# A mixture of 64 experts in units of four 32-slot tiles, with the weight ring kept by expert

### What does this kernel compute?

```python
gates = jnp.einsum('tk,tke->te', w, jax.nn.one_hot(idx, N_EXPERTS, dtype=jnp.float32))
def expert_block(args):
    xb, gb = args
    h = jax.nn.silu(jnp.einsum('td,edf->tef', xb, w_gate)) * jnp.einsum('td,edf->tef', xb, w_up)
    return jnp.einsum('tef,efd->td', h * gb[..., None].astype(h.dtype), w_down)
routed = lax.map(expert_block, (xt.reshape(-1, MOE_BLOCK, D),
                                gates.reshape(-1, MOE_BLOCK, N_EXPERTS)))
shared = (jax.nn.silu(xt @ ws_gate) * (xt @ ws_up)) @ ws_down
return (routed.reshape(T, D) + shared).reshape(B, S, D)
```

### What was edited?

Each pass over the experts is now a unit of four tiles of 32 slots. A unit holds two experts (2 and 2 tiles, or 3 and 1) or three (2, 1 and 1), in the order of `SHAPE_OF`; there are 24 such units for 62 experts and then overflow passes of two experts (at least one, which takes the last two). The four fullest of the experts that are not fixed get 96 slots, and the 32 least full get 32. The ring has four slots of one expert each, and the weights for gate and up come as one transfer of 2 MB. After a unit's up product SyncE loads gate and up of as many experts as the unit held, after its down product the down weights. The places' table is turned, sorted and used for the first one-hots ahead of the gates' table; the low parts of the tokens (`x_lo`) are made by GpSimd, no longer by VectorE; the first gathers stand between the steps of the tables. The shared expert's down product goes from the stretch ahead of the first pair into units 2 to 5, one quarter in each, and its transposes into unit 0. The loops over groups are written out.

```diff
-XU = T * 8 // CAP + 2
+XU = T * 8 // CAP + 4
 NU = E + XU
-NUP = NU + 2
-STEPS = E // 4
-FIXED = 2
-STATIC = E // 2 - 1
+TILE, QUAD = 32, 4
+STATIC = 24
+TILES = QUAD * STATIC
+COLS = TILES + 2 * XU
+COLS_P = COLS + QUAD
+FIXED = 4
+FULLEST = 4
+RING = 4
+TURN = E - 2
 GP = 4
-GROUPS = E // (2 * GP)
-HOT = (2, 3, 28, 29, 30)
-HOT_CAP, COLD_CAP = 96, 32
+GROUPS = STATIC // GP
 KEEP, HEADS = 18944, 6208
-PAIR_W = 2 * 3 * DK * FF
+EXPERT_W = 3 * DK * FF
+PAIR_W = 2 * EXPERT_W
+SHAPES = {"even": (2, 2), "full": (3, 1), "three": (2, 1, 1)}
+SHAPE_OF = (["even"] * 2 + ["three"] * 4 + ["full"] + ["three"] * 2 + ["even"] + ["three"] * 2 + ["full", "three", "full"]
+            + ["three"] * 2 + ["even"] + ["three"] * 2 + ["full", "three"] + ["even"] * 2)
...
-def rank_order():
-
-    hot = list(HOT)
-    middle = [p for p in range(FIXED, STATIC + 1) if p not in HOT]
-    rank, room = [0] * E, [CAP] * E
-    for n, p in enumerate(list(range(FIXED)) + hot + middle):
-        rank[2 * p], rank[2 * p + 1] = n, E - 1 - n
-        if p in HOT:
-            room[2 * p], room[2 * p + 1] = HOT_CAP, COLD_CAP
-    return np.array(rank, np.float32), np.array(room, np.float32)
-
-
-def tiles_of(p):
-
-    return ((0, 0, 32), (0, 32, 32), (0, 64, 32), (1, 96, 32)) if p in HOT else ((0, 0, 64), (1, 64, 64))
+def unit_plan():
+
+    next_rank = {3: FIXED, 2: FIXED + FULLEST, 1: E // 2}
+    units, rank, tiles = [], [], []
+    for u, shape in enumerate(SHAPE_OF + ["even"]):
+        units.append([])
+        for many in SHAPES[shape]:
+            units[-1].append(len(rank))
+            if len(rank) < FIXED:
+                rank.append(len(rank))
+            else:
+                rank.append(next_rank[many])
+                next_rank[many] += 1
+            tiles.append(many)
+    return units, rank, tiles
+
+
+UNITS, RANK, TILES_OF = unit_plan()
+
+
+def tiles(i):
+
+    return [(e, part) for e in UNITS[i] for part in range(TILES_OF[e])]
...
-    bonus[:2 * FIXED] += [2048.0, -2048.0, 1024.0, -1024.0]
+    bonus[:FIXED] += [4096.0, 3072.0, 2048.0, 1024.0]
...
+            def load_gate_up(slot, expert):
+
+                sp.dma_start(ring[:, slot * EXPERT_W:slot * EXPERT_W + 2 * DK * FF],
+                             A["w_gate_up"][bass.ds(expert, 1)].rearrange("a p w -> p (a w)")).then_inc(wgu_in[slot], 16)
+
+            def load_down(slot, expert):
+                sp.dma_start(ring[:, slot * EXPERT_W + 2 * DK * FF:(slot + 1) * EXPERT_W],
+                             A["w_down"][bass.ds(expert, 1)].rearrange("a (p k) n -> p (a k n)", k=FK)
+                             ).then_inc(wd_in[slot], 16)
...
-            def refill(b, uses, experts):
-                sp.wait_ge(up[b], uses)
-                load_gate_up(b, experts)
-                sp.wait_ge(down[b], uses)
-                load_down(b, experts)
+            for e in range(2, FIXED):
+                load_gate_up(e, e)
+            for e in range(2, FIXED):
+                load_down(e, e)
 
             sp.wait_ge(S["ids_ready"], 1)
-            with sp.Fori(1, STEPS - 1) as s:
-                for b in range(2):
-                    refill(b, s, experts_at(4 * s + 2 * b))
-            refill(0, STEPS - 1, experts_at(2 * STATIC - 2))
+            for i in range(STATIC):
+                nexts = [e + RING for e in UNITS[i] if e + RING < TURN]
+                if nexts:
+                    experts = [expert_at(e) for e in nexts]
+                    sp.wait_ge(up, i + 1)
+                    for e, expert in zip(nexts, experts):
+                        load_gate_up(e % RING, expert)
+                    sp.wait_ge(down, i + 1)
+                    for e, expert in zip(nexts, experts):
+                        load_down(e % RING, expert)
 
             sp.wait_ge(S["over_ready"], 2)
             over = sp.value_load(cnt[0:1, 0:1], min_val=1, max_val=XU // 2)
             with sp.Fori(0, over) as j:
-                refill(1, j + (STEPS - 1), experts_at(2 * j + E))
-
-            sp.wait_ge(up[0], STEPS)
+                experts = [expert_at(2 * j + (E + u)) for u in range(2)]
+                sp.wait_ge(S["loop_up"], j + 1)
+                for u in range(2):
+                    load_gate_up((TURN + u) % RING, experts[u])
+                sp.wait_ge(S["loop_down"], j + 1)
+                for u in range(2):
+                    load_down((TURN + u) % RING, experts[u])
...
+            for b in range(TB):
+                pool.wait_ge(S["x_hi_ready"], b + 1)
+                nc.gpsimd.tensor_tensor(x_lo[:, b], x[:, b, :].rearrange("p (q k) -> p k q", k=DK), x_hi[:, b].bitcast(F32),
+                                        ALU.subtract).then_inc(S["x_lo_ready"], 1)
...
-                dve.wait_ge(S["x_hi_ready"], b + 1)
-                tt2(x_lo[:, b], x[:, b, :].rearrange("p (q k) -> p k q", k=DK), x_hi[:, b].bitcast(F32),
-                    ALU.subtract).then_inc(S["x_lo_ready"], 1)
...
-            step(tt2(r_(2), r_(2), ps[:, 7, 0:TB * E].rearrange("p (b e) -> p b e", b=TB), ALU.add))
+            tt2(r_(2), r_(2), ps[:, 7, 0:TB * E].rearrange("p (b e) -> p b e", b=TB), ALU.add).then_inc(S["placed"], 1)
+            step(tt2(key, ps[0:E, 7, 128:129], C["bonus_col"][0:E], ALU.add))
+            step(tt2(keys, ps[0:E, 7, 192:192 + E], C["bonus"][0:E], ALU.add))
+            step(ts(ahead, keys, key, None, ALU.is_gt))
+            step(nc.vector.tensor_reduce(rank, ahead, AX.X, ALU.add))
+            ts(tile_perm, C["tile_rank"][0:E], rank, None, ALU.is_equal).then_inc(S["perm_ready"], 1)
+            ts(perm, C["rank_at"][0:E], rank, None, ALU.is_equal).then_inc(S["perm_ready"], 1)
+            dve.wait_ge(S["rt_ps"], 1)
+            nc.vector.tensor_copy(rte[:, 0, :], ps[0:E, 2, 0:T]).then_inc(S["rt_read"], 1)
...
+            dve.wait_ge(S["sorted_ps"], 1)
+            step(tt2(ru[:, :, 0:TILES], ps[:, 3, 0:TB * TILES].rearrange("p (b e) -> p b e", b=TB),
+                     C["tile_first"].unsqueeze(1).to_broadcast([P, TB, TILES]), ALU.subtract))
+            one_hots(0, 0)
+            dve.wait_ge(S["ids_ps"], 1)
+            nc.vector.tensor_copy(ids[:, 0:E], ps[0:1, 7, 384:384 + E]).then_inc(S["ids_ready"], 1)
+            dve.wait_ge(S["rt_ps"], 2)
+            nc.vector.tensor_copy(rte[:, 1, :], ps[0:E, 2, T:2 * T]).then_inc(S["rt_read"], 1)
...
-            def shared_down():
-
-                pe.wait_ge(S["rt_read"], 1)
-                pe.wait_ge(S["sh_tps_sb"], 1)
-                for b in range(TB):
-                    for c in range(2):
-                        for k in range(FK):
-                            mm(ps[:, 2 * b + c, :], hT[:, b, k * P:(k + 1) * P], wsd[:, k, c * 512:(c + 1) * 512],
-                                      start=(k == 0), stop=False, skip_group_check=True)
-
-            def gather_bank(bank, cols, ks, hot):
+            def shared_down(q):
+
+                b, c = q // 2, q % 2
+                for k in range(FK):
+                    mm(ps[:, q, :], hT_shared[:, b, k * P:(k + 1) * P], wsd[:, k, c * 512:(c + 1) * 512],
+                       start=False, stop=False, skip_group_check=True)
...
                 for k in range(DK):
-                    for u, first, many in tiles:
-                        last = mm(ps[first:first + many, 6, :], tokens(k)[:, first:first + many],
-                                  unit_w(b, u)[0][:, :, k, :], start=(k == 0), stop=(k == DK - 1))
+                    for q, (s, loads) in enumerate(slots):
+                        if k == 0 and s not in [slot for slot, _ in slots[:q]]:
+                            pe.wait_ge(wgu_in[s], 16 * loads)
+                        last = mm(ps[tile(q), 6, :], tokens(k)[:, tile(q)],
+                                  expert_w(s)[0][:, :, k, :], start=(k == 0), stop=(k == DK - 1))
+                        if k == 0 and q == 0 and isinstance(i, int) and i == STATIC - 1:
+                            last.then_inc(S["loop_down"], 1)
                     if k == DK // 2 - 1:
                         if isinstance(i, int) and i == 0:
                             tables()
+                            shared_turned()
                         if combine_first:
                             combine_before()
-                last.then_inc(up[b], 1)
+                last.then_inc(up, 1)
...
+            shared_up(1, range(1, 2))
+            pe.wait_ge(S["placed"], 1)
+            turned_table(0)
+            shared_up(1, range(2, 4))
+            pe.wait_ge(S["perm_ready"], 1)
+            sorted_table(0)
+            pe.wait_ge(S["perm_ready"], 2)
+            mm(ps[0:1, 7, 384:384 + E], C["eid"][0:E, :], order[:, 2, :]).then_inc(S["ids_ps"], 1)
+            shared_up(1, range(4, DK))
+            pe.wait_ge(S["x_lo_ready"], 2)
+            pe.wait_ge(S["x_hi_ready"], 2)
+            part(0, 0, 0)
+            pe.wait_ge(S["gates_ready"], 1)
+            turned_table(1)
+            part(0, 0, 1)
+            sorted_table(1)
+            part(0, 0, 2)
```

(175 more changed lines are left out.)

140 lines of the change are left out of this document (50 added, 90 removed).

### What did one profiled run look like?

The page is one execution under the profiler, slowest core; times in us unless marked ns, Lnnn a source line. Parts: engine busy times, 40 slices in busy tenths (PEclk is TensorE's granted clock), DMA queues, the critical chain, the costliest instruction groups (busy, mean ns, idle before and its releaser), DMA issues.

```text
span 677.9 us, 9308 instructions
## 1 busy us (share of the span) xinstructions
PE 634.9 (94%) x3558; PEld 317.4 (47%) x3558; DVE 256.0 (38%) x471; ACT 177.2 (26%) x309; POOL 34.1 (5%) x51
## 2 busy tenths in 40 slices
PE   2999779999999999999999999999999999999981
PEld 0477567455544444444454444445444444544340
DVE  6996683568132232232223223222322322222345
ACT  5386283041211212211121221112122111211121
POOL 3000000000000000000000000000000000000004
PEclk9999999999999999999999999999999999999996
DMA  8400899163069999999999999999999999999901
GB/s 325 183 1 2 140 415 417 47 246 127 1 273 406 417 415 422 420 422 421 421 421 422 422 422 422 422 422 422 423 420 422 419 420 423 420 421 420 410 28 62
DMA packets 34529, 223.43 MB, mean 330 GB/s; under 512 B 4208, under 2 KB 4528, under 8 KB 9520
## 3 DMA queue, kind: packets, MB, share of 16 engines
q1 hardware_dynamic: 33744, 221.64, 80.5%
q10 hardware_dynamic: 752, 1.32, 0.6%
HBM read 220.72 MB, written 1.05 MB: 327 GB/s over the span
## 4 chain that ended last, share of the span: by engine, by line
PE 87%; DVE 6%; ACT 4%; issue 1%; POOL 1%; ACTq 0%; POOLq 0%; DVEq 0%
PE ps L1230 83%; ACT keep L530 2%; PE ps L1596 1%; PE ps L1598 1%; DVE heads L800 1%; ACT heads L530 1%; DVE ring L800 1%; DVE st L807 1%; PE ps L1289 1%; POOL keep L517 1%; PE ps L1247 0%; DVE split L800 0%; ACT L530 0%; DVE ring L944 0%; DVE keep L800 0%
## 5 line engine op out<-in xcount | busy, mean ns | idle before, releaser
L1230 PE MATMUL ps<-ring,keep 128*64 128x512 f32 (+2 forms) x1940 | 368.1, 594 | 2.0 <-DVE gslot L1168 1.3
L1230 PEld LDWEIGHTS ps<-ring,keep 128*64 128x64 f32 (+2 forms) x1940 | 116.9, 131 | 231.5 <-issue 228.2
L530 ACT ACTIVATE keep<-ps 128x512 f32<-128x512 f32 (+2 forms) x125 | 67.1, 547 | 276.8 <-PE ps L1230 263.6
L530 ACT ACTIVATE ext<-ps,gslot 128x512 f32<-128x512 f32 x64 | 44.0, 687 | 146.2 <-PE ps L1230 146.2
L1174 DVE CAST split<-ext 128x1024 fp32r<-128x1024 f32 x32 | 22.2, 694 | 157.1 <-ACT ext L530 157.1
L1230 PE MATMUL ps<-split 128*128 128x512 f32 (+1 forms) x320 | 75.4, 381 | 0.0
L1230 PEld LDWEIGHTS ps<-split 128*128 128x128 f32 x320 | 52.9, 189 | 34.8 <-issue 25.7
L800 DVE TENSOR_TENSOR keep<-keep,ps 128x256 f32<-128x256 f32 x35 | 14.7, 420 | 142.4 <-ACT keep L530 141.5
L1230 PE MATMUL ps<-split,oneT 128*128 128x512 f32 x256 | 67.0, 403 | 0.9 <-DVE split L800 0.9
L1230 PEld LDWEIGHTS ps<-split,oneT 128*128 128x128 f32 x256 | 45.7, 189 | 10.3 <-DVE split L800 1.9
L492 POOL TENSOR_TENSOR keep<-split,keep 128x256 f32<-128x256 f32 x27 | 16.6, 616 | 483.5 <-PE ps L1598 368.2
(11 more groups left out here) (172 smaller groups left out, 364.0 us busy)
## 6 DMA issues: line engine op xcount, KB each, us to landing
ring<-in_w_gate SPq DMA_DIRECT2D x64, 1024.0 KB, 11.2
ring<-in_w_up SPq DMA_DIRECT2D x64, 1024.0 KB, 13.4
ring<-in_w_down SPq DMA_DIRECT2D x64, 1024.0 KB, 13.2
ring<-in_w_o SPq DMA_DIRECT2D x2, 2048.0 KB, 14.0
ring<-in_w_in SPq DMA_DIRECT2D x2, 1856.0 KB, 14.7
keep<-in_x SPq DMA_DIRECT2D x2, 512.0 KB, 6.3
ring<-in_w_glu SPq DMA_DIRECT2D x1, 1024.0 KB, 17.8
keep<-in_ws_gate SPq DMA_DIRECT2D x1, 1024.0 KB, 19.0
```

Of the source, the lines that this page charges most:

```text
L530: return nc.scalar.activation(out_, in_, func, **k)
L1230: return nc.tensor.matmul(o, l, r, start=start, stop=stop, **k)
```

### How long did it take before?

| what | before |
|---|---|
| median of 3 runs | 678.47 us |
| the profiled execution's own time | 679.82 us |
| its span | 677.9 us |
| granted TensorE clock, mean | 0.985 |
| PE busy | 634.9 us (94%) |
| PE weight load busy | 317.4 us (47%) |
| DVE busy | 256.0 us (38%) |
| ACT busy | 177.2 us (26%) |
| POOL busy | 34.1 us (5%) |
| DMA moved | 223.43 MB, mean 330 GB/s |
| share of PE in the chain that ended last | 87% |
| issues of w_gate, w_up, w_down | 64 each of 1 MB |
| median from issue to landing, w_gate, w_up, w_down | 11.2, 13.4, 13.2 us |

### Did it help?

Change in run time: +2.7%.

The changed kernel takes 697.96 us (median of 4 runs, 696.83 to 701.29), the kernel before 679.83 us in the same comparison (4 runs, 678.38 to 681.66). The ratio is 1.0273, 95% interval 1.0226 to 1.0321: 2.7% slower. The profiled executions have spans of 696.2 and 677.9 us, and the mean granted TensorE clock fell from 0.985 to 0.94.

What follows compares the result with a forecast made beforehand. The prediction took weight transfer in the expert stage as the harder bound and summed 678.5 - 10 (earlier first refill) - 4 (closer end) + 2 (queue bubbles) = 666 us, 8 in 10 between 657 and 678.

Steps and rivals of the forecast that it cites:

- The same bytes, each expert once: Refill stretch: every expert still loaded once, so 60 experts (188.7 MB) need about 447 us of transfer after the first refill.
- the way to a slower time (684 us): Expert stage: a 32-token expert or the fifth fullest overflows, adding a two-expert pass, some 18 us; slower overall 0.09.
- Nearly all of the work taken off TensorE becomes waiting: Expert stage: some 7 x 14 us leaves TensorE, nearly all becoming waits for weights; three-expert unit: 22 us transfer, 15 us matmuls.
- a lesser risk: Expert stage: waits of 7 us per unit could lower TensorE's clock and delay slot release; no size or separate chance given.
- 2 us for bubbles in the queue: Weight ring: four slots hold only one expert ahead of a three-expert unit, costing 2 us.
- The first refill comes 10 us earlier: Before the first refill (190.86 us): shared product and subtractions leave, gathers start before the gates are made; 10 us gained.
- a gain of 2 us each: Before the first refill: one subtraction of 2.02 us and its twin leave VectorE, within the 10 us gain.
- The end follows the last bytes 4 us more closely: Kernel's end: with TensorE waiting for weights, it follows the last down weights' bytes some 4 us more closely.
- The transfer is the harder bound: Expert stage: TensorE and DMA both read fully busy, but weight transfer, at 422 to 425 GB/s, limits more.

### Why was the prediction wrong?

The prediction was 666 us (657 to 678), faster; the kernel takes 698 us against 680 before, 2.7% slower. **The main cause: the stream of weights, which was never interrupted before, now runs dry, because the next refill waits for an up product of TensorE that starts late, often at half clock, with too little queued behind it.** From the first refill to the last it took 453.9 us instead of 436.6, and that is 17.3 of the 18.3 us between the profiled executions. With 12 unused matmuls put into TensorE's wait in each of 12 three-expert units, so that its clock was low for 17 us and not for 61, this stretch fell by 8.8 us; with all three-expert units put in one run, so that a two-expert unit stood ahead of one of them once and not seven times, it fell by 13.6 us in the profiled execution, which was 3 us faster than the median of that kernel; with both, and one subtraction put back on VectorE, it was 431.9 us, the DMA engines were never dry, and the kernel took 669.9 us, a ratio of 0.982 to the kernel before.

Step by step:

- **The same bytes, each expert once: held.** There were 64 transfers of each kind and one overflow pass; no expert ran over its room, so a further overflow pass, the way to a slower time (684 us) that was named first, did not come.
- **"Nearly all of the work taken off TensorE becomes waiting": held, and its price was missed.** The waits were 3.4 to 5.9 us in most three-expert units. The work taken off was put at some 98 us; TensorE was busy 52 us less, with part of its work at half clock, and 75 us less with all three edits (the unused matmuls left out). After the waits the clock was at 1.2 GHz, and the up product took 8.4 to 9.9 us where 7.05 us is its time at 2.4 GHz. The prediction named the clock as a lesser risk and gave it nothing in the sum.
- **"2 us for bubbles in the queue": the step that failed most.** The stretch was to take 436.6 + 2 us and took 453.9. A two-expert unit frees two slots; the three-expert unit behind it waits for the first of them, and when it starts only one gate and up (2.1 MB) and two downs are still to come, 4.2 MB, 9.8 us at 428 GB/s. In one such place the product took 9.83 us, the next weights were asked for 10.0 us after its start, and the DMA shares fell to 0.42 and 0.56 in two windows of 2 us. Behind a three-expert unit another 1 MB of down weights is on its way, about 2.4 us more. With the three-expert units in one run and the clock still low for 51 us, the DMA engines were dry for 4.7 us in place of 15.9. The average rate of the ring, from which the sum was made, does not show this; it needed one walk through the slots for each change of shape.
- **"The first refill comes 10 us earlier": it came 1.5 us later.** The shared down product did leave the stretch: with the subtraction back on VectorE, 29.4 us lay between the start of the rank products (TensorE's first step after the choice of the experts) and the first refill, 34.3 before. But the two subtractions moved to GpSimd, counted as a gain of 2 us each, held up VectorE by 2.6 us and 2.5 us and made VectorE's choice of the experts 3.2 us longer (13.5 for 10.3); after that wait TensorE's clock was at half for some 6 us. Undoing this alone brought 4.5 us. Of the rest, 2 us went to tables set among the first gathers (10.1 us from the first to the last, 8.1 before), 0.7 us to the shared transposes in unit 0, and 1.0 us was lost ahead of the edited part.
- **"The end follows the last bytes 4 us more closely": no.** It was 50.0 us from the last down refill to the end, 50.4 before. That refill comes when the last but one of the units in fixed order is done, and one more unit of about 15 us and the overflow unit follow it at TensorE's pace in both kernels.
- **"The transfer is the harder bound": held, by 1%.** In the kernel before, TensorE was busy 434.7 of 436 us and never waited for weights, so it set the pace, at 425 GB/s. But the DMA engines moved 421 GB/s at a share of 1.01, and the time from issue to landing of the gate weights grew from 8.4 to 13.9 us over the stage: the transfers were falling behind, and the ring hid it. So once work was taken off TensorE, every moment without a queued transfer cost time, and little could be gained in the middle of the stage: with all three edits three experts took 22.13 us there, and 22.18 before the change.

The three misses sum to 11.5 (first refill) + 15.3 (stretch) + 3.6 (end) = 30.4 us; the profiled span was to be 12 us shorter and became 18.3 us longer, 30.3 us in all.

What stays open: whether the one transfer of 2 MB in place of two of 1 MB is what raised the rate from 421 to 428 GB/s, since no run changed it alone; and whether all of the new order's gain comes from its fewer changes of shape, since it also moves the eight other two-expert units to the end, where TensorE again sets the pace.

### What carries over to other kernels?

When work is taken off an engine that is as busy as the transfers, ask what the engine does next: if it releases the buffers, it must not start late, and its clock after a wait is part of its time; a few unused matmuls in the wait bought 8.5 us here. In a ring, walk through what is still queued at the moment the awaited slot lands, for each pair of neighbouring shapes, and compare it with the time to the next release; an average rate hides the dry spots. Sorting the shapes cut them from 15.9 to 4.7 us, and with the unused matmuls as well none was left. An operation moved from VectorE to GpSimd is not off VectorE's path if both run at once: 2.85 us there held up operations of 0.2 us for 2.5 us.

### What did the runs show of the hardware?

- At the same DMA share of 1.01, with transfers always queued, the DMA engines moved 421 GB/s in the kernel before (three transfers of 1 MB for an expert) and 428 GB/s with all three edits (one of 2 MB and one of 1 MB). Which part the size has is open. The Trainium skill gives in "DMA: Bandwidth & Descriptors", section "Where 436 GB/s comes from", a ceiling of 435 GB/s for the 16 ports; both stay under it, by 3% and by 2%.
- TensorE never waiting for a transfer does not mean that transfers keep up: before the change the time from issue to landing of a 1 MB load grew from 8.4 to 13.9 us over some 400 us.
- Four products of 32 columns side by side with three different experts take as long as two of 64 columns: 7.05 us against 7.04 us for a unit's up product at full clock.
- Of VectorE's operations, not only one with two inputs (TENSOR_TENSOR) but also one with a single input (TENSOR_SCALAR, 0.20 us to 2.73 us) was held up by GpSimd, whose operation of 2.85 us had begun 0.1 to 0.2 us earlier.
